# The second norm of an encoder layer, taken by chunks of 512 tokens and woven into the gate/up stage

**Profiler page.** The page is one execution under the profiler, slowest core; times in us unless marked ns, Lnnn a source line. Parts: engine busy times, 40 slices in busy tenths (PEclk is TensorE's granted clock), DMA queues, the critical chain, the costliest instruction groups (busy, mean ns, idle before and its releaser), DMA issues.

```text
span 1158.5 us, 20882 instructions; the slowest of 8 cores (1150.0 to 1158.5 us)
## 1 busy us (share of the span) xinstructions
PE 980.6 (85%) x7400; PEld 496.2 (43%) x7400; DVE 413.1 (36%) x792; ACT 441.7 (38%) x779; POOL 189.4 (16%) x271
## 2 busy tenths in 40 slices
PE   0367778798687878795698979999999999999998
PEld 0223334354344344343355554444444444444453
DVE  2665565654234452425246652222222222111111
ACT  2145656555255776776725561111111111000000
POOL 2225354533422313131000000000000000000000
PEclk9989899999799889797999999999999999999999
DMA  8985423124776666460793212394222220422311
GB/s 276 302 239 138 110 91 92 64 74 66 119 140 126 125 118 140 83 91 6 192 265 130 83 73 37 55 161 95 37 37 37 37 37 1 172 99 90 131 55 55
DMA packets 59477, 123.96 MB, mean 107 GB/s; under 512 B 21104, under 2 KB 33904, under 8 KB 55280
## 3 DMA queue, kind: packets, MB, share of 16 engines
q1 hardware_dynamic: 51600, 82.15, 23.3%
q0 software_dynamic: 7200, 36.29, 18.4%
q10 hardware_dynamic: 576, 4.19, 1.2%
HBM read 122.98 MB, written 26.33 MB: 129 GB/s over the span
## 4 chain that ended last, share of the span: by engine, by line
PE 62%; ACT 14%; DVE 9%; issue 8%; DMA 2%; SPq 2%; POOL 2%; ACTq 1%; DVEq 0%; POOLq 0%
PE ps L1169 61%; ACT arena L732 3%; DVE arena L821 2%; ACT arena L636 2%; DVE arena L958 2%; ACT arena L672 1%; DMA arena<-xt 1%; ACT arena L618 1%; DMA arena<-arena 1%; ACT arena L681 1%; SPq L395 1%; ACT arena L656 1%; ACT arena L780 1%; DVE arena L1013 1%; POOL arena L455 1%
## 5 line engine op out<-in xcount | busy, mean ns | idle before, releaser
L1169 PE MATMUL ps<-arena 128*128 128x512 bf16 (+9 forms) x7064 | 961.2, 306 | 149.4 <-DVE arena L839 28.7
L1169 PEld LDWEIGHTS ps<-arena 128*128 128x128 bf16 (+3 forms) x7064 | 476.3, 105 | 626.7 <-issue 273.8
L732 ACT ACTIVATE arena<-ps 128x1024 bf16<-128x1024 f32 (+1 forms) x160 | 139.1, 893 | 81.3 <-PE ps L1169 79.6
L793 ACT ACTIVATE arena<-ps 128x512 f32<-128x512 f32 (+1 forms) x110 | 57.4, 522 | 250.1 <-PE ps L1169 249.3
L1142 DVE TENSOR_TENSOR arena<-ps,arena 128x512 bf16<-128x512 f32 (+1 forms) x110 | 63.6, 596 | 243.1 <-PE ps L1169 242.9
L1161 DVE SCALAR_TENSOR_TENSOR arena<-ps,arena 128x512 f32<-128x512 f32 x32 | 23.9, 750 | 127.7 <-PE ps L1169 119.2
L587 POOL DMA_DIRECT2D arena<-w_gu x11 | 5.8, 529 | 385.6 <-PE ps L1169 385.6
L636 ACT ACTIVATE arena<-arena 128x128 bf16<-128x128 f32 x112 | 46.1, 482 | 50.9 <-DVE arena L821 50.9
L821 DVE TENSOR_TENSOR arena<-arena 128x1024 f32<-128x1024 f32 (+1 forms) x34 | 44.6, 1313 | 47.3 <-ACT arena L629 47.3
L478 POOL TENSOR_TENSOR arena<-arena 128x512 f32<-128x512 f32 (+1 forms) x34 | 35.4, 1042 | 82.2 <-ACT arena L684 82.2
L828 DVE TENSOR_SCALAR arena<-arena 128x128 bf16<-128x128 f32 x112 | 36.0, 384 | 3.8 <-DVE arena L821 0.9
(11 more groups left out here) (112 smaller groups left out, 492.4 us busy)
## 6 DMA issues: line engine op xcount, KB each, us to landing
arena<-xt SPq DMA_DIRECT2D x32, 512.0 KB, 11.7
arena<-w_gu POOLq DMA_DIRECT2D x11, 1024.0 KB, 8.8
arena<-arena SPq DMA_DIRECT2D x256, 33.8 KB, 3.8
arena<-w_ada POOLq DMA_DIRECT2D x16, 512.0 KB, 7.0
x_scratch<-arena SPq DMA_DIRECT2D x16, 512.0 KB, 4.6
arena<-x_scratch SPq DMA_DIRECT2D x16, 512.0 KB, 6.5
yp<-arena SPq DMA_DIRECT2D x32, 256.0 KB, 2.1
arena<-w_ada ACTq DMA_DIRECT2D x4, 1024.0 KB, 15.8
```

Of the source, the lines that this page charges most:

```text
L732: e.activation(out=PT[n % 3][:, 0:w], in_=bank(pair(n), 1024)[:, 0:w], func=AF.Exp).then_inc(*sig("pt", n))
L793: e.activation(out=sil[k % 2][:, 0:n], in_=bank(bank_of("gate", f, ci))[:, 0:n], func=AF.Silu).then_inc(*sig("sil", f, ci))
L1169: return e.matmul(out=out, lhsT=lhsT, rhs=rhs, start=start, stop=stop, skip_group_check=True)
```

**Starting point.**

| what | value |
|---|---|
| time, median of 3 runs | 1161.27 us (1160.06 to 1212.47) |
| span of the profiled execution, slowest core | 1158.5 us (cores 1150.0 to 1158.5) |
| PE busy | 980.6 us, 85% of the span |
| DVE / ACT / POOL busy | 413.1 / 441.7 / 189.4 us |
| chain that ended last, by engine | PE 62%, ACT 14%, DVE 9%, issue 8%, DMA 2% |
| gate/up weight load (w_gu), 1024 KB of SBUF each, x11 | 8.8 us median from issue to landing |
| ACT table load ahead of the first Silu, at 689.53 us | 1.28 us |
| DVE residual add of one output block, 128x512 | 748 ns |
| ACT waiting for the product of tile and root on DVE, all stages | 50.9 us, the largest wait of ACT's modulate line |

**Task.**

```python
def _rmsnorm(x, g):
    x32 = x.astype(jnp.float32)
    y = x32 * lax.rsqrt(jnp.mean(x32 * x32, axis=-1, keepdims=True) + EPS)
    return (y * g.astype(jnp.float32)).astype(x.dtype)

def _layer(x, c, past, ...):
    sh1, sc1, g1, sh2, sc2, g2 = _modulation(c, w_ada, b_ada)
    u, q, k, v, logf = _mixer_inputs(x, sh1, sc1, ...)     # norm 1, one input projection
    ...                                                     # attention and a convolution module
    mix = jnp.concatenate([conv_out, attn.astype(conv_out.dtype)], axis=-1) @ w_out
    x = x + g1 * mix
    h = _rmsnorm(x, norm2_g) * (1 + sc2) + sh2
    x = x + g2 * ((jax.nn.silu(h @ w_gate) * (h @ w_up)) @ w_down)
    return x, (k, v, logf, new_conv)
```

**Patch.** The residual is held in three buffers of one chunk each, in place of one buffer for all 16 tiles. The second norm goes by chunk: ACT squares one feature block of 512 tokens at a time, GpSimd adds the eight squared blocks, TensorE sums over the partitions by a single matmul of 512 columns in f32, ACT makes the root of 512 tokens, DVE multiplies and ACT modulates all eight blocks. The first four feature blocks of gate/up of a chunk are made as soon as its norm is there: chunk 0's after the output projection of chunk 1, chunk 1's after that of chunk 2, chunk 2's after those of chunk 3 and of the sample tokens, then chunk 3's and the sample chunk's. From the fifth feature block on the order is as before. The hidden activations' buffer is laid out anew so that they overlap nothing in use.

```diff
+    EARLY = 4
+    HID_ROW = (1, 3, 5, 7, 0, 2, 4, 6) + tuple(range(8, NF))
+    GU_ORDER = [(f, ci) for ci in range(5) for f in range(EARLY)] + [(f, ci) for f in range(EARLY, NF) for ci in range(5)]
+
+    def hid(f, ci):
+
+        return hidP[:, HID_ROW[f], 512 * ci:512 * ci + 512] if ci < 4 else hidS[:, f]
...
+        def load_res(j):
+            for t in range(4):
+                e.dma_start(out=x1c[j % 3][:, t], in_=I["xt"][4 * j + t]).then_inc(*sig(f"x1_in{j}", by=16))
+
         e.wait_ge(*at("cat_c", 4, 3))
-        for t in range(8):
-            e.dma_start(out=x1[:, t], in_=I["xt"][t]).then_inc(*sig(f"x1_in{t // 4}", by=16))
+        load_res(0)
+        load_res(1)
         e.wait_ge(*at("pv", NB - 1))
         e.wait_ge(*at("tr_cat", 3, 3))
-        for t in range(8, 16):
-            e.dma_start(out=x1[:, t], in_=I["xt"][t]).then_inc(*sig(f"x1_in{t // 4}", by=16))
+        load_res(2)
         e.dma_start(out=x1S, in_=I["xst"]).then_inc(*sig("x1_in4", by=16))
         for j in range(4):
             e.wait_ge(*at("x1", j, 7))
-            for t in range(4 * j, 4 * j + 4):
-                e.dma_start(out=x1s[t], in_=x1[:, t]).then_inc(*sig("x1_out", by=16))
+            for t in range(4):
+                e.dma_start(out=x1s[4 * j + t], in_=x1c[j % 3][:, t]).then_inc(*sig(f"x1_out{j}", by=16))
+            if j == 0:
+                e.wait_ge(*at("x1_out0"))
+                e.wait_ge(*at("xsq2", 0, 7))
+                e.wait_ge(*at("y2", 0, 7))
+                load_res(3)
...
+        for j in range(4):
+            acc = acc2[j % 2]
+            if j >= 2:
+                e.wait_ge(*at("ns2", j - 2))
+            for k in range(1, 8):
+                e.wait_ge(*at("xsq2", j, k))
+                if k > 1:
+                    e.wait_ge(*at("sum2", j, k - 1))
+                e.tensor_tensor(out=acc, in0=sqr[0] if k == 1 else acc, in1=sqr[k % 4], op=ALU.add).then_inc(
+                    *sig("sum2", j, k))
...
         for g in range(2, 11):
             load_gu(g)
             if g == 3:
-                e.wait_ge(*at("x1_out"))
-                e.wait_ge(*at("ns2", 16))
+                for j in range(5):
+                    e.wait_ge(*at(f"x1_out{j}"))
+                e.wait_ge(*at("h2", 3, 7))
+                e.wait_ge(*at("h2s"))
...
-        for t in range(17):
-            src = x1[:, t] if t < 16 else x1S
-            e.wait_ge(*at("x1", t // 4, 7 if t < 16 else 0))
-            if t >= 2:
-                e.wait_ge(*at("ns2", t - 2))
-            sq = sq2[t % 2] if t < 16 else sq2[0].rearrange("p a b -> p (a b)")[:, 0:512].rearrange(
-                "p (a b) -> p a b", a=8)
-            e.activation(out=sq, in_=src, func=AF.Square).then_inc(*sig("xsq2", t))
-            if t > 0:
-                root(t - 1, rstd2[(t - 1) % 2], 6 + (t - 1) % 2, "2")
-                modulate_lo(t - 1, xr2, h2T[:, :, 128 * (t - 1):128 * t], A2, B2, "2")
...
+        def square2(j, k):
+            m = 8 * j + k
+            e.wait_ge(*at("x1", j, k))
+            if m >= 4:
+                e.wait_ge(*at("sum2", (m - 4) // 8, max((m - 4) % 8, 1)))
+            e.activation(out=sqr[k % 4].rearrange("p (i t) -> p i t", i=4), in_=x1c[j % 3][:, :, k],
+                         func=AF.Square).then_inc(*sig("xsq2", j, k))
+
+        def root2(j):
+            n = chunks[j][1]
+            r = r2[j % 2][:, 0:n]
+            e.wait_ge(*at("ns2", j))
+            if j >= 2:
+                e.wait_ge(*at("y2", j - 2, 7))
+            e.activation(out=r, in_=bank(6 + j % 2)[:, 0:n], func=AF.Ln, scale=1.0 / D, bias=eps_t).then_inc(
+                *sig("root2.ln", j))
+            e.wait_ge(*at("root2.ln", j))
+            e.activation(out=r, in_=r, func=AF.Exp, scale=-0.5).then_inc(*sig("root2.r", j))
+
+        def modulate2(j, k):
+            e.wait_ge(*at("y2", j, k))
+            e.activation(out=h2T[:, k, 512 * j:512 * j + 512], in_=yb[k % 2], func=AF.Identity, scale=A2[:, k, 0:1],
+                         bias=B2[:, k, 0:1]).then_inc(*sig("h2", j, k))
+
+        gates = [0]
+
+        def silu(f, ci):
+            k = gates[0]
+            gates[0] += 1
+            n = chunks[ci][1]
+            e.wait_ge(*at("gate", f, ci))
+            if k >= 2:
+                e.wait_ge(*at("hid", *GU_ORDER[k - 2]))
+            e.activation(out=sil[k % 2][:, 0:n], in_=bank(bank_of("gate", f, ci))[:, 0:n], func=AF.Silu).then_inc(
+                *sig("sil", f, ci))
+
+        for k in range(8):
+            square2(0, k)
+        square2(1, 0)
+        square2(1, 1)
+        root2(0)
+        for k in range(8):
+            modulate2(0, k)
+            if k % 2 == 1:
+                square2(1, 2 + k // 2)
+        square2(1, 6)
+        square2(1, 7)
+        for j in range(1, 4):
+            root2(j)
+            for f in range(EARLY):
+                modulate2(j, 2 * f)
+                modulate2(j, 2 * f + 1)
+                if j == 3 and f == 0:
+                    root2(4)
+                silu(f, j - 1)
+            if j < 3:
+                for k in range(8):
+                    square2(j + 1, k)
+            if j == 2:
+                e.wait_ge(*at("x1", 4, 0))
+                e.wait_ge(*at("sum2", 3, 4))
+                e.activation(out=sqr[0].rearrange("p (k t) -> p k t", k=8), in_=x1S, func=AF.Square).then_inc(
+                    *sig("xsq2", 4, 0))
+        for f, ci in GU_ORDER[3 * EARLY:]:
+            silu(f, ci)
...
+        def normed(j, k):
+            m = 8 * j + k
+            e.wait_ge(*at("root2.r", j))
+            if m >= 2:
+                e.wait_ge(*at("h2", (m - 2) // 8, (m - 2) % 8))
+            e.tensor_tensor(out=yb[k % 2].rearrange("p (i t) -> p i t", i=4), in0=x1c[j % 3][:, :, k],
+                            in1=r2[j % 2].rearrange("p (i t) -> p i t", i=4), op=ALU.mult).then_inc(*sig("y2", j, k))
...
+        for blk in range(8):
+            residual(0, blk)
+        residual(1, 0)
+        residual(1, 1)
+        for k in range(8):
+            normed(0, k)
+            if k % 2 == 1:
+                residual(1, 2 + k // 2)
+        residual(1, 6)
+        residual(1, 7)
+        for j in range(1, 4):
+            for f in range(EARLY):
+                normed(j, 2 * f)
+                normed(j, 2 * f + 1)
+                product(f, j - 1)
+            if j < 3:
+                for blk in range(8):
+                    residual(j + 1, blk)
...
-        def sum2(t):
-
-            R = rows(t)
-            e.wait_ge(*at("xsq2", t))
-            if t >= 2:
-                e.wait_ge(*at("rstd_act.ln2", t - 2))
-            for k in range(8):
-                v = sq2[t % 2][:, k] if t < 16 else sq2[0].rearrange("p a b -> p (a b)")[:, 64 * k:64 * k + 64]
-                m = mm(bank(6 + t % 2)[:, 0:R], ones, v, k == 0, k == 7)
-            m.then_inc(*sig("ns2", t))
-
-        e.wait_ge(*at("w_o"))
-        e.wait_ge(*at("cat_a", 3, 3))
-        e.wait_ge(*at("cat_c", 4, 3))
-        e.wait_ge(*at("s_dve.cat"))
-        for j, (t0, n) in enumerate(chunks):
+        def sum2(j):
+            n = chunks[j][1]
+            e.wait_ge(*at("sum2", j, 7))
+            if j >= 2:
+                e.wait_ge(*at("root2.ln", j - 2))
+            mm(bank(6 + j % 2)[:, 0:n], ones, acc2[j % 2] if j < 4 else sqr[0][:, 0:64], True, True).then_inc(
+                *sig("ns2", j))
...
+                if j == 1 and blk == 1:
+                    sum2(0)
+
+        def gate_up(f, ci):
             g, fo = f // 2, f % 2
-            if fo == 0:
-                e.wait_ge(*at(f"wgu{g % 2}", g))
-            for ci, (t0, n) in enumerate(chunks):
-                if f == 0:
-                    e.wait_ge(*at("h_hi2", min(4 * ci + 3, 16)))
-                    if ci < 4:
-                        e.wait_ge(*at("h_lo2", 4 * ci + 3))
-                for gu, name, freed_by in ((0, "gate", "sil"), (1, "up", "hid")):
-                    b = next_bank((freed_by, f, ci), name, f, ci)
-                    for kc in range(8):
-                        m = mm(bank(b)[:, 0:n], wgu[g % 2][:, gu, kc, 128 * fo:128 * fo + 128], h2T[:, kc, t0:t0 + n],
-                               kc == 0, kc == 7)
-                    m.then_inc(*sig(name, f, ci))
-                if f == 0 and ci < 3:
-                    for t in ((12, 13), (14, 15), (16,))[ci]:
-                        sum2(t)
+            t0, n = chunks[ci]
+            for gu, name, freed_by in ((0, "gate", "sil"), (1, "up", "hid")):
+                b = next_bank((freed_by, f, ci), name, f, ci)
+                for kc in range(8):
+                    m = mm(bank(b)[:, 0:n], wgu[g % 2][:, gu, kc, 128 * fo:128 * fo + 128], h2T[:, kc, t0:t0 + n],
+                           kc == 0, kc == 7)
+                m.then_inc(*sig(name, f, ci))
+
+        e.wait_ge(*at("w_o"))
+        e.wait_ge(*at("cat_a", 3, 3))
+        e.wait_ge(*at("cat_c", 4, 3))
+        e.wait_ge(*at("s_dve.cat"))
+        mix(0)
+        mix(1)
+        for ci in range(5):
```

(153 more changed lines are left out.)

**After the run.** New time over old: 0.9869, so faster.

| | us |
|---|---|
| before, median of 4 runs | 1160.66 |
| after, median of 4 runs | 1145.21 |
| ratio after / before | 0.9869, 95% interval 0.9845 to 0.9893 |
| forecast | 1131, range 1121 to 1144 |

The change makes the kernel faster by 1.3%, half of the forecast gain and inside the band of 2% that the prediction gave a chance of 0.20. Runs in which the cores of one die showed a lower clock (one on each side here) are left out of the ratios; the medians without them are 1160.06 and 1144.26 us.

The account below looks back on a forecast made before the run. The prediction took TensorE to set the pace where the change acts. About 46 us of sums, idle and half clock go and about 16 us of waits return: 1161.3 - 46 + 16 = about 1131 us, range 1121 to 1144.

Parts of the forecast that it names:

- The sums save 29.7 us: TensorE's f32 norm sums: one 512-column matmul per chunk, about 1.0 us each, replaces eight 128-column ones per tile; 29.7 us go.
- The old idle goes, 14.7 us, with 2 us of half clock: TensorE's idle, mostly on the root's ACT step: 14.7 us go, with about 2 us of half-clock loss behind the last gap.
- The load of the weights for blocks 4 and 5 is released too late: about 7 us of stall and 2 of half clock: Block 4's weight load, released some 2 us before needed, takes 8.8 us: about 7 us stall, 2 at half clock.
- Chunk 3's norm, with three feature blocks of gate/up to hide behind: about 3 us: At chunk 3's norm, with three gate/up blocks and no projection to hide behind: a new wait of about 3 us.
- mostly off the path: ScalarE (ACT) table switches, 1.3 us each, were claimed to lie mostly off the path.
- 2 us ahead of the first gate, 1.5 at the second sum: Chunk 0's norm, with six output blocks as cover: about 2 us at its gate, 1.5 at the second sum behind GpSimd adds.
- Slower, by a norm chain exposed at all four chunks: Strongest slower case: in-order DVE and ACT expose about 11 us per chunk, plus late weights; 44 + 10 us waits, 1169 us.

**Why the prediction was wrong.**

The forecast was 1131 us: 46 us removed, 16 given back. The measured time is 1145.2 us (1144.3 over the runs that count in the ratio), ratio 0.9869. The direction was right; the size of what comes back was not.

**The main cause of the measured gain is the work taken off TensorE.** The f32 norm sums, eight matmuls per tile of 128 tokens, became seven GpSimd additions and one matmul per chunk of 512. Over the stretch from the first output projection to the weight load for feature blocks 8 and 9, TensorE's work at full clock fell from 175.9 to 148.5 us, by 27.4 us (medians of the eight cores). With the additions put back on TensorE as accumulating matmuls, and the rest of the change kept, the kernel took 1167.3 us, 23 us more than the changed kernel and 0.6% more than the kernel before: without the lighter sums no gain is left.

**The main cause of the shortfall is idle time of TensorE, and the half clock behind it.** The forecast had 14.7 us of idle replaced by about 14. Measured, idle in that stretch went from 13.1 to 22.0 us and the loss to the clock from 4.3 to 6.4 us. Net: 27.4 of work gained, 8.9 and 2.1 given back, 16.4 in all; the time fell by 15.8. The forecast's own terms, added up, came to 30.9. Of the 14.5 us between, 8.5 are new idle time, 4.4 the loss to the clock (most of it behind the gaps), and 2.3 the sums; the old idle time and clock gave 0.7 more than forecast.

Step by step:

- *The sums save 29.7 us.* 27.4 measured. Near enough; a 512-column f32 matmul at four times the 128-column price was a fair bound.
- *The old idle goes, 14.7 us, with 2 us of half clock.* Measured, 13.1 and 4.3 us stood there. The 14.7 had counted 1.0 us ahead of the first output projection, which is outside the stretch (so the forecast's 31.8, 1.9 and 14.7 make 48.4 us, where it had 47.4 left to account for). The clock was read from the slowest core alone, which had one stretch of half clock; on the other seven a gap of 2.79 us ahead of it was followed by another. And for the new order the forecast priced half clock behind one gap only. The changed kernel has three gaps over 3.6 us on its slowest core, and behind each the granted clock is 0.50 for over 2 us. The Trainium skill, TensorE: Matmul & The Clock Gate, "What's actually happening", says that "the default state is throttled, and activity releases the throttle"; by that rule a busy stage pays anew for each long gap, and the trace agrees.
- *The load of the weights for blocks 4 and 5 is released too late: about 7 us of stall and 2 of half clock.* The mechanism is right, the term is too small. The load goes out at 715.41, TensorE runs dry at 715.80 and starts again at 725.83: 10.03 us on the slowest core, 7.8 to 10.4 on the eight. I had allowed 2 us of work left behind the release and 8.8 us for the load; 0.4 us were left, and the load took 9.8. With these weights in a place of their own, released by the last output projection, the kernel took 1130.4 us, 13.9 less: 9.4 us less idle and 3.1 us less lost to the clock. So this stall, forecast at 9 us, is worth about 13. It is the largest single cost of the change.
- *Chunk 3's norm, with three feature blocks of gate/up to hide behind: about 3 us.* 6.6 us measured, and this is the step whose reasoning failed. I took three feature blocks as cover and the norm's chain as something that runs beside them. But DVE and ACT each run in order, and the code puts two multiplications, two modulations, a Silu and a product in a ring: DVE's next multiplication stands behind the product, which waits for the Silu, which stands behind the modulations. One turn takes 3.48 us, about what TensorE needs for a feature block of one chunk (one such block alone took 3.61 us), so the norm never catches up with what the root and two table loads of 1.28 us, which I had called mostly off the path, put it behind. With DVE's next two multiplications ahead of the product a turn took 1.90 us and the wait 1.68 us. With both repairs the kernel took 1126.6 us, ratio 0.9723.
- *2 us ahead of the first gate, 1.5 at the second sum.* The first is 3.69 us on the slowest core and 0.8 to 4.7 on the eight, and it is not only chunk 0's norm: on the slowest core DVE had stood 5.4 us for the load of chunk 1's residual, with the DMA share at 1.00, and held up the norm behind it; on a core without this wait the gap was 0.9 us. The wait at the second sum is 0 to 1.2 us, 0 on the slowest core. Not forecast were 1.76 and 1.00 us behind GpSimd's additions at the third and fourth sums, and 0.47 and 0.84 us for a Silu that frees a PSUM bank. Together 7.8 us for 3.5. No run here took these waits alone away, so what each is worth in the time stays open.
- *Slower, by a norm chain exposed at all four chunks.* Not seen: chunks 1 and 2 have an output projection between, and their norms are ready; TensorE waits for a norm only at chunks 0 and 3.

**What to carry to other kernels.**

When a consumer is pulled forward, follow every buffer it holds: four early feature blocks on two double buffers release both at the last moment, and the next load has nothing to hide behind. When two in-order engines feed each other, add up one full turn of the ring and compare it with the pace of the engine that they serve; engines that are busy a third of the time can still set the time. And put a price on each long new gap of TensorE twice, once as idle time and once as the half-clock stretch behind it; here that held for every gap from 3.18 us up and for none up to 1.77 us.

**What the runs showed of the hardware that was not expected.**

- Gaps of TensorE and the clock behind them, in this stage. Over all eight cores of the kernel before, the changed kernel and its four variants, 212 gaps of 0.7 to 1.77 us were followed by no half clock, 59 gaps of 3.18 to 10.75 us were all followed by 0.50, and of 28 gaps of 2.18 to 2.92 us 19 were. The same gap of 2.79 us in the kernel before was followed by half clock on seven cores and not on the eighth. On core 0 it ends at 676.00 (window, length, busy and count, granted clock, DMA share, GB/s):

```profile
677.27:679.27 2.00, 2.00 (x11) 0.50 0.00 0
```

- How long the clock stays low differs for the same gap. Behind the wait for chunk 3's norm, 6.62 us in the changed kernel, it was 0.50 for 2.41 us and 0.94 over the next 3.00. With the weights of blocks 4 and 5 in a place of their own the same wait was 6.46 us, and the clock was still low after 3 us:

```profile
693.37:696.00 2.63, 2.63 (x7) 0.50 0.00 0
696.00:699.00 3.00, 3.00 (x9) 0.54 0.00 0
```

  So the same wait cost 1.4 us of clock there (2.41 x 0.50 + 3.00 x 0.06) and 2.7 us here (2.63 x 0.50 + 3.00 x 0.46).
- A granted clock of 0.81 without a gap: in the profiled execution of the changed kernel cores 4 to 7 had it in the middle of the output projection, where TensorE had been busy without a break; cores 0 to 3 did not. On core 4:

```profile
589.27:591.27 2.00, 2.00 (x9) 0.81 1.02 211
```

- The GpSimd addition of 128x512 f32 takes 1.27 us alone and longer beside DVE's two-input multiplications, which are slower too (0.86 us each in place of 0.65). The timelines of POOL and DVE in the changed kernel:

```profile
604.32 1.27 POOL L621 TENSOR_TENSOR arena<-arena 128x512 f32<-128x512 f32 x1 [3.02 <-ACT arena L820]
606.25 1.62 POOL L621 TENSOR_TENSOR arena<-arena 128x512 f32<-128x512 f32 x1 [0.66 <-ACT arena L820]
608.48 1.67 POOL L621 TENSOR_TENSOR arena<-arena 128x512 f32<-128x512 f32 x1 [0.61 <-ACT arena L820]
```

```profile
603.16 1.28 DVE L1202 TENSOR_TENSOR arena<-arena 128x512 f32<-128x512 f32 x2
...
605.02 1.72 DVE L1202 TENSOR_TENSOR arena<-arena 128x512 f32<-128x512 f32 x2
...
607.33 1.70 DVE L1202 TENSOR_TENSOR arena<-arena 128x512 f32<-128x512 f32 x2
```

The Trainium skill, GPSIMD Engine Reference, "Specifications", has the SBUF interfaces of GpSimd shared with VectorE, with contention for instructions of two SBUF inputs; the rows agree.
- A switch of ACT's table cost 1.28 us and nothing beside it: in the changed kernel the activation ahead of a switch ends at 686.30, the table load runs from 686.32 and the Silu starts at 687.61.
